# Attention on one Trainium2 core: score tiles in the order 7 6 5 4 sample 0 1 2 3, value products by whole key rows

## The chip, the cores and the metric

The kernel runs on one core of a Trainium2 chip. The time is device microseconds of one launch, the median of three runs. The engines are PE (TensorE; its weight loads stand as PEld in the profile), DVE (VectorE), ACT (ScalarE), POOL (GpSimd) and SP (SyncE, which issues the DMAs). Each works through its own queue in program order and waits on semaphores.

## The reference

One inference step of a two-layer encoder. Layer 0 mixes by multi-head latent attention, block-causal over 64-frame chunks; layer 1 by forgetting attention with four key heads for sixteen query heads. Each layer ends with a SwiGLU feed-forward of width 2816 and a gated embedding. There are 1024 prompt frames, and 32 sample frames that also read 256 cached rows. What matters here is, per head and per block of 128 queries:

```python
pr = jax.nn.softmax(sc, axis=-1).astype(v.dtype)
return jnp.einsum('bhqs,bshd->bqhd', pr, v)
```

Query block i of the prompt needs the keys of blocks 0 to i; the sample needs 288 keys. All of it is float32 to the caller; the kernel carries operands as a high and a low float32r part and adds the products.

## The kernel before

Both layers call one attention, sixteen heads each, in a loop over pairs of heads (L1323 on PE, L1917 on ACT, L2578 on DVE, L1026 on POOL). A head is nine **steps**, one score tile each, in the order of ORDER (L178): tile i is query block i against its (i + 1) x 128 keys, tile 8 is the sample.

A **score tile** goes through the engines so: PE makes the scores in PSUM (`scores`, banks 0 to 3 by S_BANK, L204); DVE takes the negated maximum (`neg_max`, L2585); ACT the exponential with row sums (`exps`, L1936), which frees the banks; DVE the reciprocal (`invert`, L2593, one step later); POOL multiplies the probabilities by it (`normalise`, L1034).

The probabilities then pass through PE in **chunks** of up to four 128 x 128 blocks (CHUNKS, L196). A chunk is transposed into PSUM bank 4 or 5 (`turn`, L1382), copied to a high part by ACT (`hi`, L1945) and a low part by DVE (`lo`, L2598), and multiplied by the values (`pv`, L1406), two chunks behind its transposes. A **run** (RUNS, L183) is a set of query tiles whose chunks go together; before, the runs are (6, 7), (8,), (4, 5), (0, 1), (2, 3), and a product takes two neighbouring blocks, the same key block for two tiles, 256 columns. RUN_STEPS (L184) says at which step each of a head's eleven chunks is turned; a number of 9 or more lies in the steps of the next head. A run's first chunk waits on PE for POOL to have normalised the run's last tile (`turn_waits`, L1367).

At each step the engines issue in this order, which is written out by hand (`pair`, L1419, L1954, L2618):

- PE: the step's scores, then for each chunk of the step its transposes and the products of the chunk two before;
- ACT: the first chunk's high part, the output's high part if one is due (L1952), the exponential of the step's tile, then the second chunk's high part;
- DVE: the step's maximum, the reciprocal of the step before, then for each chunk its low part and the sums of an output that is due (`out_low`, L2616, and `out_partial`, L2608).

Scores wait until the exponential of the last tile in the same banks is done (`banks_before`); an exponential waits until that tile's probabilities of the head before are transposed (`last_turn`); transposes wait until the low part two chunks before is taken out of the same bank. The outputs of tiles 4 to 7 gather in bank 7, those of 0 to 3 and of the sample in bank 6; `part_needed` makes a run's first product wait until the output before it is out of the bank. SP loads the queries and keys of the head after next when a head's scores are done and its values when its products are done (L745 to L749).

Of the kernel before, what the change touches and what calls it, by code (L numbers as in the profile page):

```python
# [7 lines left out]

# [1 line left out]

# [9 lines left out]
P = 128  # L22
# [152 lines left out]

ORDER = [7, 6, 8, 0, 5, 4, 1, 2, 3]  # L178
STEPS = len(ORDER)
PAIR = 2 * STEPS  # L180
TURN_SLOTS = 4
PV_LAG, OUT_LAG, LOW_LAG = 2, 2, 4
RUNS = [(6, 7), (8,), (4, 5), (0, 1), (2, 3)]  # L183
RUN_STEPS = [5, 6, 6, 7, 8, 9, 10, 11, 12, 12, 13]  # L184
DRAIN = 5


def blocks_of(run):

    if run == (8,):  # L190
        return [(k, 8) for k in range(3)]
    a, b = run
    return [(k, t) for k in range(b) for t in (a, b)] + [(b, b)]


CHUNKS = []  # L196
for _run in RUNS:
    _all = blocks_of(_run)
    CHUNKS += [(_run, _all[_k:_k + 4], _k == 0, _k + 4 >= len(_all)) for _k in range(0, len(_all), 4)]
HC = len(CHUNKS)  # L200
assert HC == len(RUN_STEPS)
KEYS = [(_i + 1) * P for _i in range(8)] + [DEC + PAST]

S_BANK = {7: 0, 6: 2, 8: 0, 0: 1, 5: 2, 4: 0, 1: 2, 2: 3, 3: 2}  # L204
PROB_AT = {_i: sum(KEYS[:_i]) for _i in range(9)}

OUT_PARTS = [(8,), (4, 5, 6, 7), (0, 1, 2, 3)]
# [1 line left out]
PART_OF = {_i: _p for _p, _t in enumerate(OUT_PARTS) for _i in _t}  # L209
# [12 lines left out]
def part_needed(run, hp):  # L222

    if run == (8,):
        return 3 * (hp - 1) + PART_OF[0] + 1
    if run == (0, 1):
        return 3 * hp + PART_OF[8] + 1
    return 3 * (hp - 1) + PART_OF[7] + 1 if run == (6, 7) else None


def chunk(c):
# [82 lines left out]
def build_program(nc, io):  # L314
    with ExitStack() as ctx:
# [22 lines left out]
        krh, x = at("rope_key_hi", [P, TK], F32R, up_h + 2 * TK * 4)  # L338
        assert x <= n_off + KD * T * 4
        krl, x = at("rope_key_lo", [P, TK], F32R, up_l + 2 * TK * 4)  # L340
# [53 lines left out]
        wsum, x = at("weight_sums", [P, 2, HW], F32, ffn_end)  # L394
        assert x <= ffn_end + 4 * NB * TB
        part, x = at("seven_parts", [P, 2, TB], F32, ffn_end + 4 * NB * TB)
# [30 lines left out]
        for b in range(2):  # L427
            for tiles, name, shape in ((qh, "q_hi", [P, T]), (ql, "q_lo", [P, T]), (kh, "k_hi", [P, TK]),
                                       (kl, "k_lo", [P, TK]), (vv, "v_both", [P, KT, 2, VD])):
                tile, o = at(f"{name}{b}", shape, F32R, o)  # L430
# [775 lines left out]
        def _(pe):  # L1206
# [92 lines left out]
            for half in range(2):  # L1299
                pe.wait_ge(w_rdy[half], USED["uv"][half] + 1)  # L1300
                for kt in range(KT):
                    g = GROUP0["uv"] + half * KT + kt
                    rows = min(P, TK - kt * P)
                    bank_free(g)
                    for k in range(2):
                        c = slice(kt * P, kt * P + rows)
                        bh, bl = wcols(half, k * 512, 512)
                        mm = three(ps[0:rows, bank(g), :], cvh[:, k, c], cvl[:, k, c], bh, bl, k == 0, k == 1)
# [3 lines left out]
            for u, rope in enumerate(UQ_UNITS):  # L1312
                pe.wait_ge(w_rdy[u % 2], u // 2 + USED["uq"][u % 2] + 1)
                for n in range(6):
                    m, b = (n % 2, n // 2) if rope else (n // NB, n % NB)
                    g = GROUP0["uq"] + 6 * u + n
                    pe.wait_ge(lin_ev, g - (LBANKS - 1))
                    for k in range(4):
                        ah, al = wcols(u % 2, (m * 4 + k) * P, P)
                        mm = three(ps[:, bank(g), 0:TB], ah, al, nh[:, k, cols_of(b)], nl[:, k, cols_of(b)], k == 0, k == 3)  # L1320
                    mm.then_inc(lin_rd, 1)

            def attn_pe(layer):  # L1323
# [63 lines left out]
                def pv(i, c, first):  # L1387

                    run, of, begins, ends = chunk(c)
                    hp = c // HC  # L1390
                    if begins:

                        need = part_needed(run, hp)
                        if need is not None and not (first and need <= 0):
                            pe.wait_ge(at_olo, i * 6 + (3 * layer * H + need))
                    if c % HC == 0 and not (first and c == 0):
                        pe.wait_ge(at_v[hp % 2], (i + (-1 if c < 0 else 0)) * (16 * V_DMAS) + v_ready(layer, 1))
                    pe.wait_ge(at_lo, i * (2 * HC) + (base_c + c + 1))

                    def products(kt, j, n, tile, kr, M):  # L1400
                        halves = vv[hp % 2][0:kr, kt if tile < 8 else 8 + kt, :, :].rearrange("p x d -> p (x d)")
                        q0 = tile % 4 * P if tile < 8 else 0
                        out = ps[:, 6 + tile // 4 if tile < 8 else 6, q0:q0 + (n - 1) * P + M]
                        for h, buf in enumerate((pth, ptl)):
                            p = buf[0:kr, turn_slot(c), j:j + n, 0:M]
                            mm = nc.tensor.matmul(out, halves, p.rearrange("p t q -> p (t q)") if n > 1 else p[:, 0, :],  # L1406
                                                  start=kt == 0 and h == 0, stop=ends and j + n == len(of) and h == 1)
                        return mm

                    if run == (8,):  # L1410
                        for j, (kt, tile) in enumerate(of):
                            mm = products(kt, j, 1, tile, P if kt < 2 else DEC, DEC)
                    else:
                        for j in range(0, len(of), 2):
                            kt, tile = of[j]
                            mm = products(kt, j, min(2, len(of) - j), tile, P, P)
                    mm.then_inc(at_pv, 1)

                def pair(i, first, drain=False):  # L1419
# [290 lines left out]
            for tt in range(9):  # L1710
                rows = min(P, T - tt * P)
                mm = nc.tensor.matmul(ps[0:rows, 6, tt:tt + 1], sums["s4"][:, tt * P:tt * P + rows], ones[:, 0:1],
                                      start=True, stop=True)
# [4 lines left out]
            for tt in range(9):  # L1718
                g = GROUP0["vb"] + tt
                rows = min(P, T - tt * P)  # L1720
                bank_free(g)
                for k in range(KD):
                    bh, bl = wcols(1 + k // 4, (k % 4) * KVH * HD, KVH * HD)
                    c = slice(tt * P, tt * P + rows)
                    mm = three(ps[0:rows, bank(g), 0:KVH * HD], nh[:, k, c], nl[:, k, c], bh, bl, k == 0, k == KD - 1)
                mm.then_inc(lin_rd, 1)
            with pe.Fori(0, 4) as i:
                for s in range(2):
                    pe.wait_ge(w_rdy[s], i + (USED["qb"][s] + 1))
                    for b in range(NB):  # L1730
                        n = GROUP0["qb"] + s * NB + b
                        pe.wait_ge(lin_ev, i * 6 + (n - (LBANKS - 1)))
                        for k in range(KD):
                            ah, al = wcols(s, k * P, P)
                            mm = three(ps[:, bank(n), 0:TB], ah, al, nh[:, k, cols_of(b)], nl[:, k, cols_of(b)],
                                       k == 0, k == KD - 1)
# [1529 lines left out]
```

## Time and profile before

| | |
|---|---|
| median of 3 runs | 3078.17 us (3077.83 to 3079.18) |
| the profiled execution | 3077.48 us, span 3075.7 us, mean granted clock 0.971 |
| PE busy | 2912.2 us (95%), 18226 matmuls |
| DVE, ACT, POOL busy | 2020.0 us (66%), 1247.8 us (41%), 1620.5 us (53%) |
| attention, layer 0 and layer 1 | about 261 to 550 us and 1760 to 2045 us of the span |

Busy shares are means over stages with different limits, so the stretches of the attention are read by themselves. A matmul's recorded duration includes its way through the array: two start closer together than one lasts.

### The profile page before, as it was taken

What the parts mean: (1) busy time and instruction counts of PE and PEld (TensorE: products, weight loads), DVE (VectorE), ACT (ScalarE), POOL (GpSimd) and SP (SyncE); (2) the same over time, 40 slices, a digit from 0 to 9 for tenths busy, and PEclk for the clock granted to TensorE, in tenths of its full rate; (3) what the DMA queues carried; (4) which work ended last, traced back from release to release, by engine and by line L of the source; (5) the groups of instructions that cost most, each with busy time, mean ns of one, the idle gap of its engine ahead of it and who ended that gap; (6) DMA issues with size and microseconds to landing.
All of it is one profiled execution on the core that took longest, in us unless ns stands there. A gap on an engine that the chain in (4) does not pass through costs nothing.

```text
span 3075.7 us, 55101 instructions
## 1 busy us (share of the span) xinstructions
PE 2912.2 (95%) x18226; PEld 2799.1 (91%) x18226; DVE 2020.0 (66%) x3893; ACT 1247.8 (41%) x2651; POOL 1620.5 (53%) x1239
## 2 busy tenths in 40 slices
PE   7899999989999999998989899999899999999987
PEld 7888888988999999998878888889899999999887
DVE  4646998366666666667575489964766666666775
ACT  4225777244322322225352177753522232232452
POOL 4223555566545545546454455554754554554663
PEclk9999999999999999998999999999899999999999
DMA  3496554320111111112103566532211111111301
GB/s 117 154 321 208 126 126 93 118 84 35 44 59 41 45 57 41 49 65 102 49 15 140 171 155 152 134 82 71 82 43 60 42 44 58 41 48 55 129 32 57
DMA packets 174144, 272.58 MB, mean 89 GB/s; under 512 B 96128, under 2 KB 122256, under 8 KB 173520
## 3 DMA queue, kind: packets, MB, share of 16 engines
q1 hardware_dynamic: 174032, 271.11, 29.0%
q8 instruction: 67, 1.10, 0.1%
q14 instruction: 45, 0.37, 0.0%
HBM read 201.32 MB, written 69.87 MB: 88 GB/s over the span
## 4 chain that ended last, share of the span: by engine, by line
PE 62%; issue 14%; POOL 12%; DVE 7%; ACT 2%; DMA 2%; SPq 1%; POOLq 0%; DVEq 0%; ACTq 0%
PE ps L1558 27%; PE ps L1209 10%; PE ps L1211 10%; PE ps L1210 10%; POOL probs L1034 8%; PE ps L1498 2%; DVE sublayer_out L2408 1%; DVE act_lo L2423 1%; PE ps L1230 1%; POOL pre_sums L991 1%; PE ps L1244 1%; DVE pre_sums L2384 1%; DVE post_sums L2384 1%; DMA kA_lo<-stage_lo 1%; DVE stage_lo L2507 1%
## 5 line engine op out<-in xcount | busy, mean ns | idle before, releaser
L2661 DVE TENSOR_TENSOR sublayer_out<-ps,sublayer_out 128x352 f32<-128x352 f32 x1008 | 527.2, 524 | 477.6 <-PE ps L1211 474.5
L1209 PE MATMUL ps<-act_hi,weight_hi 128*128 128x352 f32 (+2 forms) x1344 | 457.9, 341 | 31.2 <-DVE weight_lo L2452 11.5
L1034 POOL TENSOR_TENSOR probs<-probs,row_inv 128x1024 f32<-128x1024 f32 (+8 forms) x288 | 312.2, 1094 | 287.3 <-DVE row_inv L2593 287.0
L1210 PE MATMUL ps<-act_lo,weight_hi 128*128 128x352 f32 (+2 forms) x1344 | 444.0, 330 | 0.0
L1211 PE MATMUL ps<-act_hi,weight_lo 128*128 128x352 f32 (+2 forms) x1344 | 443.9, 330 | 0.0
L1558 PE MATMUL ps<-act_hi,weight_lo 128*128 128x352 f32 x1280 | 413.8, 323 | 0.0
L1558 PE MATMUL ps<-act_hi,weight_hi 128*128 128x352 f32 x1280 | 413.3, 323 | 0.0
L1558 PE MATMUL ps<-act_lo,weight_hi 128*128 128x352 f32 x1280 | 412.9, 323 | 0.0
L969 POOL TENSOR_TENSOR weight_lo<-weight_raw,weight_hi 128x1024 fp32r<-128x1024 f32 x111 | 274.1, 2469 | 220.4 <-ACT weight_hi L1983 203.3
L1112 POOL TENSOR_TENSOR weight_lo<-weight_raw,weight_hi 128x512 fp32r<-128x512 f32 x160 | 205.1, 1292 | 248.3 <-ACT weight_hi L2066 248.3
L1209 PEld LDWEIGHTS ps<-act_hi,weight_hi 128*128 128x128 f32 (+2 forms) x1344 | 259.5, 193 | 40.2 <-issue 24.3
L1210 PEld LDWEIGHTS ps<-act_lo,weight_hi 128*128 128x128 f32 (+2 forms) x1344 | 259.8, 193 | 5.5 <-issue 1.3
L1211 PEld LDWEIGHTS ps<-act_hi,weight_lo 128*128 128x128 f32 (+2 forms) x1344 | 258.8, 193 | 2.6
L955 POOL TENSOR_TENSOR weight_hi<-weight_raw,ones 128x1024 fp32r<-128x1024 f32 x55 | 107.8, 1960 | 270.3 <-PE ps L1211 211.2
L1558 PE MATMUL ps<-token_sums,weight_hi 128*128 128x352 f32 x960 | 245.8, 323 | 0.0
L1936 ACT ACTIVATE probs<-ps,neg_max 128x1024 f32<-128x1024 f32 (+8 forms) x288 | 205.3, 713 | 95.7 <-DVE neg_max L2585 94.6
L1112 POOL TENSOR_TENSOR weight_lo<-weight_sums,weight_hi 128x512 fp32r<-128x512 f32 x160 | 207.9, 1300 | 65.8 <-ACT weight_hi L2066 65.8
L1558 PEld LDWEIGHTS ps<-act_hi,weight_lo 128*128 128x128 f32 x1280 | 241.1, 188 | 0.0
L1558 PEld LDWEIGHTS ps<-act_lo,weight_hi 128*128 128x128 f32 x1280 | 241.0, 188 | 0.0
L1558 PEld LDWEIGHTS ps<-act_hi,weight_hi 128*128 128x128 f32 x1280 | 240.6, 188 | 0.0
L2066 ACT ACTIVATE weight_hi<-weight_raw 128x512 fp32r<-128x512 f32 x160 | 101.3, 633 | 337.3 <-PE ps L1558 337.3
L2598 DVE TENSOR_TENSOR probs_t_lo<-ps,probs_t_hi 128x512 fp32r<-128x512 f32 (+3 forms) x384 | 210.7, 556 | 37.6 <-ACT probs_t_hi L1945 32.1
(223 smaller groups left out, 7533.3 us busy)
## 6 DMA issues: line engine op xcount, KB each, us to landing
weight_raw<-units SPq DMA_DIRECT2D x199, 512.0 KB, 3.7
k_hi<-kB_hi SPq DMA_DIRECT2D x32, 328.0 KB
residual_kept<-residual SPq DMA_DIRECT2D x6, 1408.0 KB, 7.1
residual<-residual_kept SPq DMA_DIRECT2D x6, 1408.0 KB, 10.5
kA_hi<-stage_hi SPq DMA_DIRECT2D x8, 656.0 KB, 3.0
kA_lo<-stage_lo SPq DMA_DIRECT2D x8, 656.0 KB, 4.7
k_hi<-kA_hi SPq DMA_DIRECT2D x16, 328.0 KB
k_lo<-kA_lo SPq DMA_DIRECT2D x16, 328.0 KB
```

Source lines behind the costliest of these rows:

```text
L955: pool.tensor_tensor(wh[:, slot, :], wraw[:, slot, :], ones[:, 0:1].to_broadcast((P, UW)), ALU.mult).then_inc(w_hi[slot], 1)
L969: pool.tensor_tensor(wl[:, slot, :], wraw[:, slot, :], wh[:, slot, :].bitcast(F32), ALU.subtract).then_inc(w_rdy[slot], 1)
L1034: pool.tensor_tensor(p, p, rinv[0:M, k:k + 1].to_broadcast((M, KEYS[tile])), ALU.mult).then_inc(at_p, 1)
L1112: pool.tensor_tensor(weight_block(wl, j), block_source(j), weight_block(wh, j).bitcast(F32), ALU.subtract).then_inc(sem_, 1)
L1209: nc.tensor.matmul(out, ah, bh, start=first, stop=False)
L1210: nc.tensor.matmul(out, ah, bl, start=False, stop=False)
L1211: return nc.tensor.matmul(out, al, bh, start=False, stop=last)
L1558: mm = nc.tensor.matmul(ps[:, bank, 0:TB], a, x_, start=start and i == 0 and pas == 0, stop=stop and end, skip_group_check=onto)
L1936: nc.scalar.activation(pr[0:M, PROB_AT[tile]:PROB_AT[tile] + KEYS[tile]], score_tile(tile), ACT.Exp, bias=nmx[0:M, k:k + 1], accum_out=rsu ...
L2066: nc.scalar.activation(weight_block(wh, j), block_source(j), ACT.Copy).then_inc(sem_, 1)
L2598: last = V.tensor_tensor(dst, src, hi.bitcast(F32), ALU.subtract)
L2661: V.tensor_tensor(y[:, m, c], src, y[:, m, c], ALU.add).then_inc(f_acc, 1)
```

## The change

ORDER becomes 7 6 5 4 8 0 1 2 3 and the runs (4, 5, 6, 7), (8,) and (0, 1, 2, 3). A chunk is one key row: one key block for every tile of the run that sees it, four blocks down to three, and the last two rows (two blocks and one) together. There are still eleven chunks per head, six of four blocks, four of three, and the sample's. The products group by key row, so that one goes over up to four tiles, 512 columns. RUN_STEPS has two chunks at each of the steps 6, 7, 8 and 9, one at 10, 11 and 12, and none at steps 4 and 5 of a head; the sample's chunk stands fifth, at step 8. S_BANK gives tile 5 the banks of tile 7 and tile 4 those of 6. The two conditions of `part_needed` follow the new runs.

```diff
--- before.py
+++ after.py
@@ -8,6 +8,7 @@
 
 
 
+import itertools
 from contextlib import ExitStack
 
 import concourse.bass as bass
@@ -175,33 +176,40 @@
 
 
 
-ORDER = [7, 6, 8, 0, 5, 4, 1, 2, 3]
+ORDER = [7, 6, 5, 4, 8, 0, 1, 2, 3]
 STEPS = len(ORDER)
 PAIR = 2 * STEPS
 TURN_SLOTS = 4
 PV_LAG, OUT_LAG, LOW_LAG = 2, 2, 4
-RUNS = [(6, 7), (8,), (4, 5), (0, 1), (2, 3)]
-RUN_STEPS = [5, 6, 6, 7, 8, 9, 10, 11, 12, 12, 13]
+RUNS = [(4, 5, 6, 7), (8,), (0, 1, 2, 3)]
+RUN_STEPS = [6, 6, 7, 7, 8, 8, 9, 9, 10, 11, 12]
 DRAIN = 5
 
 
-def blocks_of(run):
+def chunks_of(run):
 
     if run == (8,):
-        return [(k, 8) for k in range(3)]
-    a, b = run
-    return [(k, t) for k in range(b) for t in (a, b)] + [(b, b)]
-
-
-CHUNKS = []
-for _run in RUNS:
-    _all = blocks_of(_run)
-    CHUNKS += [(_run, _all[_k:_k + 4], _k == 0, _k + 4 >= len(_all)) for _k in range(0, len(_all), 4)]
+        return [[(k, 8) for k in range(3)]]
+    rows = [[(k, t) for t in run if t >= k] for k in range(run[-1] + 1)]
+    if len(run) == 2:
+        every = sum(rows, [])
+        return [every[k:k + 4] for k in range(0, len(every), 4)]
+    return rows[:-2] + [rows[-2] + rows[-1]]
+
+
+def flagged(run):
+
+    every = chunks_of(run)
+    return [(run, x, k == 0, k == len(every) - 1) for k, x in enumerate(every)]
+
+
+_wide, _sample, _narrow = [flagged(_run) for _run in RUNS]
+CHUNKS = _wide[:4] + _sample + _wide[4:] + _narrow
 HC = len(CHUNKS)
 assert HC == len(RUN_STEPS)
 KEYS = [(_i + 1) * P for _i in range(8)] + [DEC + PAST]
 
-S_BANK = {7: 0, 6: 2, 8: 0, 0: 1, 5: 2, 4: 0, 1: 2, 2: 3, 3: 2}
+S_BANK = {7: 0, 6: 2, 5: 0, 4: 2, 8: 0, 0: 1, 1: 0, 2: 1, 3: 2}
 PROB_AT = {_i: sum(KEYS[:_i]) for _i in range(9)}
 
 OUT_PARTS = [(8,), (4, 5, 6, 7), (0, 1, 2, 3)]
@@ -223,9 +231,9 @@
 
     if run == (8,):
         return 3 * (hp - 1) + PART_OF[0] + 1
-    if run == (0, 1):
+    if run == (0, 1, 2, 3):
         return 3 * hp + PART_OF[8] + 1
-    return 3 * (hp - 1) + PART_OF[7] + 1 if run == (6, 7) else None
+    return 3 * (hp - 1) + PART_OF[7] + 1 if run == (4, 5, 6, 7) else None
 
 
 def chunk(c):
@@ -1411,9 +1419,9 @@
                         for j, (kt, tile) in enumerate(of):
                             mm = products(kt, j, 1, tile, P if kt < 2 else DEC, DEC)
                     else:
-                        for j in range(0, len(of), 2):
-                            kt, tile = of[j]
-                            mm = products(kt, j, min(2, len(of) - j), tile, P, P)
+                        for kt, row in itertools.groupby(enumerate(of), lambda x: x[1][0]):
+                            row = list(row)
+                            mm = products(kt, row[0][0], len(row), row[0][1][1], P, P)
                     mm.then_inc(at_pv, 1)
 
                 def pair(i, first, drain=False):
```

## Rows read from the trace of the kernel before

**Rows 1.** Stretches, one pair each: length, PE, PEld, DVE, ACT, POOL, clock, DMA.

```profile
368.83:404.51 35.68, 34.99 (x250) 31.26 (x249) 32.14 (x73) 26.96 (x67) 19.52 (x18) 1.00 0.53 120
1866.83:1901.47 34.64, 32.95 (x242) 29.20 (x240) 31.90 (x73) 26.56 (x67) 19.52 (x18) 1.00 0.64 146
```

**Rows 2.** Waits in that pair of layer 0: total us, times, longest.

```profile
POOL probs L1034 <- DVE row_inv L2593: 16.2, 14, 2.7
...
DVE probs_t_lo L2598 <- ACT probs_t_hi L1945: 1.7, 4, 0.8
...
DVE neg_max L2585 <- PE ps L1211: 0.8, 3, 0.3
```

**Rows 3.** Timeline, PE in layer 0: start us, duration us, instruction.

```profile
405.15 0.28 PE L1406 MATMUL ps<-probs_t_lo,v_both 128*128 128x256 f32 x1
...
405.27 0.28 PE L1406 MATMUL ps<-probs_t_hi,v_both 128*128 128x256 f32 x1
...
408.03 0.39 PE L1210 MATMUL ps<-k_lo,q_hi 104*128 104x512 f32 x1
...
408.26 0.39 PE L1211 MATMUL ps<-k_hi,q_lo 104*128 104x512 f32 x1
```

**Rows 4.** Timeline around one 1024-key score tile: the engines' hand-offs.

```profile
400.95 0.60 PE L1382 MATMUL ps<-ident,probs 128*128 128x128 f32 x4
401.15 1.23 DVE L2585 TENSOR_REDUCE neg_max<-ps 128x1 f32<-128x1024 f32 x1 [0.31 <-PE ps L1211]
...
401.67 0.60 ACT L1945 ACTIVATE probs_t_hi<-ps 128x512 fp32r<-128x512 f32 x1 [0.30 <-PE ps L1382]
...
402.29 0.15 DVE L2593 RECIPROCAL row_inv<-row_sum 128x1 f32<-128x1 f32 x1
...
402.36 0.67 DVE L2598 TENSOR_TENSOR probs_t_lo<-ps,probs_t_hi 128x512 fp32r<-128x512 f32 x1
...
402.49 1.12 ACT L1936 ACTIVATE probs<-ps,neg_max 128x1024 f32<-128x1024 f32 x1 [0.22 <-DVE neg_max L2585]
...
403.79 0.60 ACT L1945 ACTIVATE probs_t_hi<-ps 128x512 fp32r<-128x512 f32 x1
```

**Rows 5.** Groups by shape in the pair: DVE, ACT, POOL; total, mean ns, idle before.

```profile
L2598 DVE TENSOR_TENSOR probs_t_lo<-ps,probs_t_hi 128x512 fp32r<-128x512 f32 x13 | 8.9, 685 | 1.6 <-ACT probs_t_hi L1945 1.5
L2598 DVE TENSOR_TENSOR probs_t_lo<-ps,probs_t_hi 128x384 fp32r<-128x384 f32 x8 | 4.4, 548 | 0.4 <-ACT probs_t_hi L1945 0.2
...
L2585 DVE TENSOR_REDUCE neg_max<-ps 32x1 f32<-32x288 f32 x2 | 0.9, 446 | 0.1
...
L2598 DVE TENSOR_TENSOR probs_t_lo<-ps,probs_t_hi 128x64 fp32r<-128x64 f32 x2 | 0.4, 202 | 0.0
L2608 DVE TENSOR_TENSOR out_partial<-ps,act_hi 64x32 f32<-64x32 f32 x2 | 0.4, 196 | 0.1
...
L1945 ACT ACTIVATE probs_t_hi<-ps 128x512 fp32r<-128x512 f32 x12 | 7.1, 595 | 1.1 <-PE ps L1406 0.5 <-PE ps L1382 0.3
L1945 ACT ACTIVATE probs_t_hi<-ps 128x384 fp32r<-128x384 f32 x8 | 3.9, 482 | 2.0 <-PE ps L1382 1.4 <-PE ps L1406 0.6
...
L1936 ACT ACTIVATE probs<-ps,neg_max 128x640 f32<-128x640 f32 x2 | 1.6, 796 | 0.0
L1936 ACT ACTIVATE probs<-ps,neg_max 128x512 f32<-128x512 f32 x2 | 1.4, 689 | 1.8 <-DVE neg_max L2585 1.8
L1936 ACT ACTIVATE probs<-ps,neg_max 128x384 f32<-128x384 f32 x2 | 1.2, 582 | 1.6 <-DVE neg_max L2585 1.6
...
L1034 POOL TENSOR_TENSOR probs<-probs,row_inv 128x768 f32<-128x768 f32 x2 | 2.9, 1469 | 1.7 <-DVE row_inv L2593 1.7
L1034 POOL TENSOR_TENSOR probs<-probs,row_inv 128x640 f32<-128x640 f32 x2 | 2.5, 1257 | 1.1 <-DVE row_inv L2593 1.1
```

**Rows 6.** Stretches just before layer 1's attention and at its start.

```profile
1756.70:1760.10 3.40, 0.00 (x0) 0.00 (x0) 2.82 (x5) 1.78 (x2) 0.00 (x0) 1.00 0.96 348
1760.10:1773.70 13.60, 12.31 (x44) 10.17 (x45) 7.42 (x16) 7.01 (x17) 7.00 (x6) 0.50 0.86 244
```

## The prediction

> **What bounds the kernel now.** I read first the busy time by stretch, over one pair of heads in each layer's attention [rows 1]. The pair repeats with little change, eight times per layer, so the length of the stretch is the period: 35.68 us in layer 0 and 34.64 in layer 1, or 17.84 and 17.32 us per head. Two engines stand close to that: PE busy 34.99 and 32.95 us, DVE 32.14 and 31.90 (16.07 and 15.95 per head). ACT (27) and POOL (19.5) have room. Outside the two attentions the change touches nothing, so all of its effect is in these 32 head periods.
>
> Then I read who waited in the same pair [rows 2]. POOL's waits are those of an engine with room. DVE waited 1.7 us for ACT's high halves (probs_t_hi) and 0.8 us for PE. Its idle time is 35.68 - 32.14 = 3.54, so 1.0 us per pair, 0.5 per head, is small gaps. No row of PE waiting for POOL stands in that pair: every transpose finds its probabilities normalised. The order 7 6 8 0 5 4 1 2 3 with its run steps keeps four steps, with other chunks' work in them, between the last tile of a run and the run's first transpose.
>
> **The change, part by part.**
>
> *Wider products.* Before, the value products of a head are 46: 16 for tiles 6 and 7, 6 for the sample, 12 for 4 and 5, 4 for 0 and 1, 8 for 2 and 3. After, a key row is one product pair: 16 + 6 + 8 = 30. That takes away 16 matmuls and 16 weight loads per head, 512 of each in all; the columns stay the same. What does one matmul less save? Two 256-column products start 0.12 us apart, and two 512-column score products 0.23 [rows 3]. So one wide product costs what two narrow ones do, and the loads lie beside the columns. No row shows a 512-column value product; the ends are 0.23 (the score row) and 0.24 (two narrow ones), which makes 0.01 us per pair, nothing. Two single-block pairs (128 columns) per head go too, at most 0.1 us. I take 0.
>
> The Trainium skill, page "TensorE: Matmul & The Clock Gate", section "Back-to-back issue gap", says that in a stream of loads and matmuls a 512-column one takes about 131 ns and a 128-column one about 81. By that page a 256-column one lies between, and the six full key rows of a head would save 0.4 to 1.6 us as an estimate (4 x 81 - 2 x 131 ns per row to 4 x 131 - 2 x 131). The rows differ, and the measurement decides.
>
> *The order, and chunks bunched on wide tiles.* Counts and sizes of chunks (six of four blocks, four of three, the sample) stay, and so do DVE's, ACT's and POOL's instructions. What moves is when they stand in the in-order queues. At a step ACT does: high half of the first chunk, exponential of the step's tile, high half of the second chunk. DVE does: maximum of the step's tile, reciprocal of the one before, low half of the first chunk, low half of the second. So at a step with two chunks DVE's second low half waits for maximum, exponential and high half in turn. Before, the two-chunk steps carry tiles 0 and 1 (128 and 256 keys). After, they carry 1, 2, 3 and 7, and none stands at steps 4 and 5.
>
> The hand-offs [rows 4]: maximum's end (401.15 + 1.23) to exponential 0.11; exponential's start to the next high half 1.30 for 1.12 of work, so 0.18 past its end; high half's end to low half 0.09; first of four transposes to high half 0.72. A reciprocal occupies DVE 0.07, since the next piece starts that much later. DVE's holes per head, each the chain less what DVE can do meanwhile (durations from [rows 5]):
> A, step 0, tile 7 with chunks 6 and 7: 0.11 + 1.30 + 0.48 (high half, three blocks) + 0.09 = 1.98; meanwhile a reciprocal 0.07, low half 0.55, the sample's partial 0.20. Hole 1.16.
> B, step 8, tile 3 with the sample and chunk 5: 0.11 + 0.69 + 0.18 + 0.60 + 0.09 = 1.67; meanwhile 0.07 and two short low halves, 0.20 each at most. Hole 1.20.
> C, step 7, tile 2 with chunks 2 and 3: 0.11 + 0.58 + 0.18 + 0.60 + 0.09 = 1.56; meanwhile 0.07 + 0.69. Hole 0.80.
> D, steps 3 to 6: the first transpose of tiles 4 to 7 now needs tile 4, the score tile only three steps back, with no chunk at steps 4 and 5 to fill the time. Counted from the end of tile 4's maximum: reciprocal of tile 5 0.16 and hand-off 0.1, POOL's 768 columns 1.47 and 640 columns 1.26 in its queue (tile 4's own exponential, 0.11 + 0.80 + 0.18, and reciprocal end before its turn), hand-off 0.1, transposes to high half 0.72, high half 0.60, 0.09: 4.50. Meanwhile four reciprocals 0.28, a three-block low half 0.55, the sample's maximum 0.45, and tiles 0's and 1's, some 0.35 each as an estimate from the 288-key row; together 1.98. Hole 2.52. Behind this wait on PE stand the last two products of the head before and the scores of tiles 2 and 3; behind those, everything.
>
> The run of tiles 0 to 3 has two steps left, from 8 to 10. POOL's 512 columns (under the 1.26 of 640) start behind tile 7's maximum; DVE needs that chunk's low half only behind tile 6's maximum, over 1 us on. I add nothing: hole A covers it, and without that cover it would be some 0.4 us per head.
>
> Sum of the holes 5.68. DVE's period is its busy time, the gaps and the holes: 16.07 + 0.5 + 5.7 = 22.25 in layer 0, 15.95 + 0.5 + 5.7 = 22.1 in layer 1, that is 4.4 and 4.8 us longer per head, times 16 each: 70.6 + 76.8 = 147 us. DVE's own old waits (1.2 per head) are thereby replaced, not added. I bound the holes from both sides: if every reciprocal takes its recorded 0.15 instead, they shrink by some 0.6 (about 128 us in all); and no gain from the reorder can be larger than all of today's non-busy DVE time less the gaps, 1.3 us per head.
>
> *Score banks.* Tile 5 now takes tile 7's banks two steps later, 4 those of 6, 8 those of 5, 1 that of 8. PE so waits for exponentials at tiles 4, 8 and 1. I cost these at nothing: DVE, not PE, sets the pace there, and is itself behind. If that cover were gone, they would be some 1.5 us per head, inside the range.
>
> *Queues.* SP's key and value loads hang on the last scores of a head (step 8, as before) and on its last product (step 15 in both: chunk 10 leads its product by two chunks). They move nowhere within the head. The partial outputs keep their count; the wide run's moves to step 11, with its sum behind the first chunk of the next head.
>
> The profiled execution took 3077.48 us, 0.7 under the median of the runs: 3077.5 + 147 + 0.7 = 3225.
>
> **The rivals.**
>
> *The clock falls as well.* Steps 3 to 6 leave PE little but three small score tiles in some 6 us. The rows show what idling does: PE had 0.00 busy in 3.4 us before layer 1's attention, and the next 13.6 us ran at 0.50 of the clock [rows 6], the 1.2 GHz level. At half clock the four-transposes-to-high-half time grows by about 0.4, and the products and scores of steps 6 and 7 twice as long delay the next two high halves by about 1 us. If half of the heads fall, with 0.4 to 1.4 each, that is 6 to 22 us; if all, up to 45: 3231 to 3270, say 3250. Against it: PE's waits are split by scores, and none is 3.4 us long. The same page, section "Part 1: The HAM clock gate (the "warmup" mystery)", holds the throttled clock to be the default that activity lifts; [rows 6] agree.
>
> *Only the normalising wait counts.* If ACT and DVE catch up in D's hole, A to C overlap with it and only D is left, 2.5 less the 1.2 of old waits: 1.3 us times 32, 3119. For it: D leaves ACT idle too. Against: A, B and C come after D, in an order that the queues force.
>
> *PE stays the bound, and the change is faster.* The two engines' waits would have to shrink. Its place is DVE's queue: it decides where the holes add up to less than the 1.2 us per head waited now. Then DVE's busy time and gaps, 16.6 and 16.45, are the floor whatever the products cost: 1.24 and 0.87 less per head, times 16, or 34 us: 3044. For it: two score tiles no longer stand between the wide run's. Against: hole A alone is that long.
>
> *It does nothing that shows.* The products fall by 512 but DVE paces both orders alike: 3078. Against it speak the same holes.
>
> **How the numbers follow.** Chances: the forecast 0.52, the clock 0.28, the normalising wait alone 0.12, faster 0.05, nothing 0.03. The range takes in the first two and reaches more than half the way to the third: 3160 (2.6 us per head) to 3285 (5 us per head, and the clock down in every head). About 0.2% (6 us) is what a measurement of this kernel can tell from no change. Faster 0.05, within it 0.03, slower 0.92.
>
> **What would show it.** Right: a pair takes about 44 us in both layers; DVE's busy share in attention falls from 90% to about 73%, with its idle time ended by ACT's high halves; PE's transposes wait for POOL once per head, some 2 us; PE's matmuls are 512 fewer, and 512-column value products start 0.23 apart. Wrong: PE's idle time stays under 1 us per head; or a pair takes 38 us with only the one wait on POOL; or the granted clock is 0.50 over long parts of attention, with matmuls twice as far apart.

## The result, and the profile after

The kernel after takes 3208.47 us (median of 4 runs, 3202.9 to 3209.56), against 3078.0 for the kernel before beside it: a ratio of 1.0423, 95% interval 1.0409 to 1.0436. It is slower by 130 us, 17 us less than forecast. The profiled execution took 3202.9 us, 125.4 more than the one of before.

The page after, its busy times and the groups in which DVE and PE have the most new idle time (total and mean, then idle time ahead and what ended it), and the first of these groups on the page before:

```profile
PE 2949.7 (92%) x17714; PEld 2797.9 (87%) x17714; DVE 2025.4 (63%) x3893; ACT 1250.0 (39%) x2651; POOL 1619.6 (51%) x1239
...
L2606 DVE TENSOR_TENSOR probs_t_lo<-ps,probs_t_hi 128x512 fp32r<-128x512 f32 (+3 forms) x384 | 210.5, 555 | 142.9 <-ACT probs_t_hi L1953 141.2
...
L1390 PE MATMUL ps<-ident,probs 128*128 128x128 f32 (+2 forms) x1248 | 219.7, 300 | 40.1 <-POOL probs L1042 33.1
```

```profile
L2598 DVE TENSOR_TENSOR probs_t_lo<-ps,probs_t_hi 128x512 fp32r<-128x512 f32 (+3 forms) x384 | 210.7, 556 | 37.6 <-ACT probs_t_hi L1945 32.1
```

PE does 512 matmuls less and DVE the same work as before. What is new is idle time: DVE's low halves wait 141 us for ACT's high halves, where they waited 32, and transposes wait 33 us for POOL, where they waited 0.5. POOL idles more, too, but has room. (The lines of the attention stand 8 further down: the low half L2598 is L2606 here.)

Stretches, one pair in each layer, as in [rows 1] (length, PE, PEld, DVE, ACT, POOL, clock, DMA):

```profile
351.24:394.22 42.98, 36.86 (x217) 30.51 (x216) 32.36 (x73) 27.05 (x67) 19.36 (x18) 0.96 0.44 100
...
1951.87:1995.95 44.08, 37.14 (x211) 31.28 (x210) 32.37 (x73) 27.06 (x67) 19.36 (x18) 0.88 0.49 112
```

A pair takes 43 to 44 us, where it took 35.68 and 34.64. DVE is busy for 32.4 us of it, about as before: 75% and 73%, where it was 90% and 92%. The granted clock is below 1.00, which it was not before.

Waits in the next pair of layer 0, as in [rows 2] (total us, times, longest):

```profile
DVE probs_t_lo L2606 <- ACT probs_t_hi L1953: 8.6, 8, 2.1
...
PE ps L1217 <- ACT probs L1944: 3.6, 4, 1.7
...
PE ps L1390 <- POOL probs L1042: 1.7, 3, 0.8
```

DVE's wait for high halves grew from 1.7 to 8.6 us; and PE now waits 3.6 us for exponentials and 1.7 us for POOL. The timeline of one head whose clock stays up shows where (start, duration, instruction, idle time ahead):

```profile
347.27 0.48 PE L1414 MATMUL ps<-probs_t_hi,v_both 128*128 128x512 f32 x1
...
347.58 0.40 PE L1414 MATMUL ps<-probs_t_lo,v_both 128*128 128x512 f32 x1
...
347.82 0.39 PE L1217 MATMUL ps<-k_hi,q_hi 104*128 104x512 f32 x1
...
347.92 1.12 ACT L1944 ACTIVATE probs<-ps,neg_max 128x1024 f32<-128x1024 f32 x1 [0.55 <-DVE neg_max L2593]
...
349.02 0.48 ACT L1953 ACTIVATE probs_t_hi<-ps 128x384 fp32r<-128x384 f32 x1
...
349.54 0.56 DVE L2606 TENSOR_TENSOR probs_t_lo<-ps,probs_t_hi 128x384 fp32r<-128x384 f32 x1 [0.98 <-ACT probs_t_hi L1953]
...
356.87 0.39 PE L1217 MATMUL ps<-k_hi,q_hi 104*128 104x256 f32 x1 [1.71 <-ACT probs L1944]
...
357.53 0.42 DVE L2593 TENSOR_REDUCE neg_max<-ps 128x1 f32<-128x256 f32 x1 [0.45 <-PE ps L1219]
...
358.27 0.66 PE L1390 MATMUL ps<-ident,probs 128*128 128x128 f32 x4 [0.78 <-POOL probs L1042]
...
359.67 0.69 DVE L2606 TENSOR_TENSOR probs_t_lo<-ps,probs_t_hi 128x512 fp32r<-128x512 f32 x1 [1.65 <-ACT probs_t_hi L1953]
...
364.34 0.69 DVE L2606 TENSOR_TENSOR probs_t_lo<-ps,probs_t_hi 128x512 fp32r<-128x512 f32 x1 [0.44 <-ACT probs_t_hi L1953]
...
367.80 0.69 DVE L2606 TENSOR_TENSOR probs_t_lo<-ps,probs_t_hi 128x512 fp32r<-128x512 f32 x1 [0.93 <-ACT probs_t_hi L1953]
```

The four holes of the prediction stand there one by one: A 0.98 (at 349.54), C 0.44 (364.34), B 0.93 (367.80), and D in three pieces, 0.45 and 1.65 and one of 0.31 (at 356.93, not shown): 4.76 us in this head. PE's first idle time in D is for the sample's exponential (1.71, tile 1's banks), its second for the normalising (0.78).

DVE's marks cut a head into **three stretches**: from the start of tile 7's maximum to the end of tile 4's; from there to the wide run's first transposes (the normalising wait); from there to the next tile 7's maximum. Two heads with the clock at full, and one without:

```profile
346.59:355.19 8.60, 8.21 (x51) 6.71 (x50) 7.43 (x15) 6.29 (x13) 4.62 (x3) 1.00 0.48 116
355.19:358.27 3.08, 0.62 (x3) 0.42 (x4) 2.01 (x8) 1.81 (x6) 2.81 (x3) 1.00 0.00 0
358.27:368.40 10.13, 9.49 (x58) 7.53 (x58) 7.11 (x14) 5.89 (x15) 2.28 (x4) 1.00 0.59 145
...
411.88:420.10 8.22, 7.70 (x49) 6.49 (x48) 7.14 (x17) 5.68 (x13) 4.57 (x3) 1.00 0.46 105
420.10:423.05 2.95, 0.83 (x5) 0.49 (x4) 1.91 (x9) 1.80 (x6) 2.80 (x3) 1.00 0.00 0
423.05:432.61 9.56, 9.11 (x56) 7.30 (x56) 6.56 (x14) 5.43 (x15) 2.29 (x4) 1.00 0.60 145
...
389.57:398.17 8.60, 8.33 (x54) 7.04 (x52) 7.43 (x15) 6.43 (x13) 4.62 (x3) 1.00 0.57 121
398.17:401.25 3.08, 0.62 (x3) 0.42 (x4) 2.01 (x8) 1.81 (x6) 2.81 (x3) 0.92 0.00 0
401.25:411.88 10.63, 10.56 (x58) 8.88 (x58) 7.11 (x14) 6.01 (x15) 2.28 (x4) 0.86 0.52 122
```

Heads of the first two kinds, 21.81 and 20.73 us, take turns, in both layers: a pair at full clock is 42.54. The third head shows what the clock takes: the first two stretches keep their length to 0.01 us, and the third is 0.50 us longer than in the first head. Behind each layer's first head, 14 heads in each layer have marks at both ends; in 21 of these 28 the clock fell, and took up to 0.98 us of a third stretch.

So the 125 us can be put together. Six pairs of each layer average 43.22 and 43.60 us; before they were 35.67 and 34.65. At full clock the 16 pairs cost (42.54 - 35.67) x 8 + (42.54 - 34.65) x 8 = 118 us; the clock adds (0.68 + 1.06) x 8 = 14. The sum, 132, is some 7 too much. Most of that stands at the end of each layer's attention: from the sixteenth head's first mark to the next layer's first mark, or to the end of the program, the kernel after takes only 0.9 and 1.7 us more, where half of a pair's growth would be 3.8 and 4.5.

### The profile page after: what moved, and what is told of

Its sections match the earlier page's. It is cut to its first block, busy times and chain, and to the rows that moved or that the text cites. A ratio compares the mean times of both kernels' runs of the same rounds, so it can differ in the third digit from the quotient of the medians.

```text
span 3201.1 us, 54027 instructions
## 1 busy us (share of the span) xinstructions
PE 2949.7 (92%) x17714; PEld 2797.9 (87%) x17714; DVE 2025.4 (63%) x3893; ACT 1250.0 (39%) x2651; POOL 1619.6 (51%) x1239
## 4 chain that ended last, share of the span: by engine, by line
PE 62%; issue 17%; POOL 11%; DVE 6%; ACT 2%; DMA 2%; SPq 1%; POOLq 0%; DVEq 0%; ACTq 0%
PE ps L1566 26%; PE ps L1217 11%; PE ps L1219 11%; PE ps L1218 10%; POOL probs L1042 8%; PE ps L1506 2%; POOL pre_sums L999 1%; DVE sublayer_out L2416 1%; PE ps L1238 1%; PE ps L1252 1%; DMA kA_lo<-stage_lo 1%; DVE pre_sums L2392 1%; DVE act_lo L2431 1%; POOL post_sums L999 1%; DMA weight_raw<-units 1%
## 5 line engine op out<-in xcount | busy, mean ns | idle before, releaser
L2606 DVE TENSOR_TENSOR probs_t_lo<-ps,probs_t_hi 128x512 fp32r<-128x512 f32 (+3 forms) x384 | 210.5, 555 | 142.9 <-ACT probs_t_hi L1953 141.2
L1390 PE MATMUL ps<-ident,probs 128*128 128x128 f32 (+2 forms) x1248 | 219.7, 300 | 40.1 <-POOL probs L1042 33.1
L1953 ACT ACTIVATE probs_t_hi<-ps 128x512 fp32r<-128x512 f32 (+3 forms) x384 | 185.0, 492 | 146.1 <-PE ps L1390 141.8
```

What stands on the lines that cost most here:

```text
L1390: mm = nc.tensor.transpose(ps[0:kr, 4 + c % 2, j * P:j * P + M], pr[0:M, PROB_AT[tile] + kt * P:PROB_AT[tile] + kt * P + kr], ident[0:M, 0:M])
L1953: last = nc.scalar.activation(dst, src, ACT.Copy)
L2606: last = V.tensor_tensor(dst, src, hi.bitcast(F32), ALU.subtract)
```

## The experiments

The theory to be tested: a head is the three stretches in a row, each with its own holes, and the holes come from where chunks stand in ACT's and DVE's queues; the products' width does nothing. Rivals: the products' form has a cost or a gain of its own, only the normalising wait counts, or the clock is most of it. All ratios are to the kernel before.

### Products of at most 256 columns

The first key row of a run keeps its 512 columns.

```diff
-  mm = products(kt, row[0][0], len(row), row[0][1][1], P, P)
+  step = 2 if kt else 4
+  for x in range(0, len(row), step):
+      mm = products(kt, row[x][0], min(step, len(row) - x), row[x][1][1], P, P)
```

> The changed kernel with value products of at most two blocks (256 columns) in every key row but the first. Queue theory (DVE waits in line behind ACT's exponentials and behind the normalising; PE has over 4 us per head to spare): no difference, 3200 to 3215 us. Rival, the width of the products matters: if a 512-column product costs less than two of 256, slower by at least 0.5 us per head, 3224 or more; if it costs more, 3192 or less.

Measured: 3214.66 us (3208.52 to 3218.18), ratio 1.0452 (1.0432 to 1.0472), whose interval overlaps the one of after. A head at full clock, with 384 more matmuls in the program:

```profile
346.25:354.85 8.60, 8.33 (x55) 6.94 (x54) 7.43 (x15) 6.33 (x13) 4.62 (x3) 1.00 0.46 105
354.85:357.93 3.08, 0.62 (x4) 0.43 (x4) 2.01 (x8) 1.81 (x6) 2.81 (x3) 1.00 0.00 0
357.93:368.06 10.13, 9.61 (x66) 8.05 (x66) 7.11 (x15) 5.87 (x15) 2.28 (x4) 1.00 0.59 143
```

All three stretches are those of after, to 0.01 us. At full clock the width is worth nothing here, either way; PE has idle time in each of these stretches, so what a product costs PE itself is read from where the products start, further down. The 6 us between the medians lie at the edge of what the intervals tell apart. Whether the added matmuls cost something in heads in which the clock fell (third stretches of up to 11.39 us, 11.11 in after) is not shown.

### The exponential last at a two-chunk step

ACT makes both high halves first, so that DVE's second low half no longer waits behind maximum and exponential.

```diff
                             if c >= OUT_LAG or not first:
                                 outs(i, c - OUT_LAG)
-                            while todo:
-                                exps(i, todo.pop(), first)
                         while todo:
                             exps(i, todo.pop(), first)
```

> The changed kernel with ACT's order at a two-chunk step turned: both high halves, then the exponential. Queue theory: DVE's low half of the second chunk no longer waits for an exponential, holes A, B and C (1.0, 0.9 and 0.45 us per head in the changed kernel's trace) go, the exponentials come about 0.5 us later: 1.0 to 2.3 us less per head, 3135 to 3177 us. Rival, only the normalising wait counts: 3208 or slower by the later exponentials, up to 3225.

Measured: 3179.67 us (3174.98 to 3180.6), 1.034 (1.0323 to 1.0357): 29 us faster than after, 3 beyond the theory's bound. A full-clock head in layer 0, of the 20.73 kind, and in layer 1 the first stretch of one:

```profile
322.25:330.37 8.12, 8.12 (x56) 7.25 (x54) 7.34 (x16) 6.26 (x13) 4.57 (x3) 1.00 0.54 132
330.37:333.32 2.95, 0.74 (x5) 0.42 (x4) 1.91 (x9) 1.81 (x6) 2.80 (x3) 1.00 0.00 0
333.32:342.09 8.77, 8.52 (x51) 6.78 (x52) 6.55 (x15) 5.46 (x14) 2.29 (x4) 1.00 0.54 128
...
1910.97:1918.62 7.65, 7.65 (x53) 6.50 (x51) 7.26 (x16) 6.08 (x13) 4.61 (x4) 1.00 0.84 189
```

The third stretch, with holes B and C, falls from 9.56 to 8.77; the second stays; the first gains only 0.10 in layer 0 (8.22 to 8.12) and 0.57 in layer 1, since PE is now busy through all of it. And the waits in twelve heads of layer 0's attention say the same, first of this kernel, then of after:

```profile
DVE probs_t_lo L2604 <- ACT probs_t_hi L1953: 28.4, 32, 2.1
...
DVE neg_max L2591 <- PE ps L1219: 19.6, 36, 0.8
```

```profile
DVE probs_t_lo L2606 <- ACT probs_t_hi L1953: 50.9, 51, 2.1
...
DVE neg_max L2593 <- PE ps L1219: 5.8, 12, 0.5
```

DVE's wait for high halves is 28.4 us, where after has 50.9, and the maxima wait 19.6 us for scores, where it was 5.8. A hole taken away uncovers PE. The clock falls in more heads, too: in layer 0 the steady ones but this take 20.6 to 22.6 us.

The same edit alone in the kernel **before**:

> The kernel before with ACT's order at a two-chunk step turned: both high halves, then the exponential. Its two-chunk steps carry the tiles 0 and 1, whose exponentials are short. Queue theory: nothing to win there, 3070 to 3084 us. If it is faster than that, the kernel before has such holes too.

Measured: 3075.74 us, 0.9995 (0.9986 to 1.0004), pairs of 35.66 and 34.63. Where the two-chunk steps stand at the tiles with 128 and 256 keys, the order costs nothing.

### Two chunks at a step with a longer exponential, in the kernel before

```diff
-RUN_STEPS = [5, 6, 6, 7, 8, 9, 10, 11, 12, 12, 13]
+RUN_STEPS = [5, 6, 6, 7, 8, 9, 9, 10, 11, 12, 13]
```

One of the two-chunk steps moves from tile 0's to tile 7's.

> The kernel before, its order and runs kept, with run steps 5 6 6 7 8 9 9 10 11 12 13: the second two-chunk step stands at tile 7 (step 9) and not at tile 0 (step 12). Queue theory: a hole like A appears, 0.5 to 1.0 us per head: 3093 to 3110 us. Rival, only the normalising wait counts: it is not touched, 3072 to 3084 us.

Measured: 3094.23 us (3091.54 to 3096.65), 1.0057 (1.0042 to 1.0072); a pair takes 36.55 and 36.13 us, 0.44 and 0.74 more per head. At tile 7's step the second low half now reads

```profile
390.43 0.69 DVE L2598 TENSOR_TENSOR probs_t_lo<-ps,probs_t_hi 128x512 fp32r<-128x512 f32 x1 [1.10 <-ACT probs_t_hi L1945]
```

As expected: a two-chunk step at tile 7 brings hole A without any other part of the change, and with the clock at full. It costs less than its 1.10 us (1.18 in the head behind), because two of DVE's waits in the kernel before go with it: tile 6's maximum waited 0.24 and 0.23 us for scores (403.27 and 421.56 there), and the second low half at tile 0's step 0.80 and 0.46 (408.64 and 426.39).

### One chunk at step 9

```diff
-RUN_STEPS = [6, 6, 7, 7, 8, 8, 9, 9, 10, 11, 12]
+RUN_STEPS = [6, 6, 6, 7, 7, 8, 8, 9, 10, 11, 12]
```

> The changed kernel with run steps 6 6 6 7 7 8 8 9 10 11 12: one chunk at step 9 beside tile 7, the sample's chunk second at step 7, a three-block chunk second at step 8. Queue theory: hole A (1.0) goes, B falls from 0.9 to about 0.5 and C from 0.45 to about 0.25, 1.6 us per head: 3155 us, 3140 to 3175. Rival, only the normalising wait counts: 3200 to 3215.

Measured: 3216.77 us (3215.49 to 3217.76), 1.0459 (1.0442 to 1.0477). The theory's expectation failed. A full-clock head:

```profile
350.96:359.33 8.37, 7.26 (x47) 5.98 (x45) 7.01 (x12) 5.74 (x11) 4.62 (x3) 1.00 0.54 122
359.33:362.41 3.08, 0.86 (x7) 0.52 (x5) 2.02 (x8) 1.81 (x6) 2.81 (x3) 1.00 0.00 0
362.41:372.91 10.50, 9.96 (x60) 8.01 (x61) 7.68 (x17) 6.03 (x16) 2.28 (x4) 1.00 0.48 110
```

Hole A is gone, but the first stretch gained 0.23 and the third lost 0.37: the chunk and the sample's products now stand on PE ahead of tile 7's scores, and DVE waits for those instead. Its maxima in layer 0, where after has 5.8 us:

```profile
DVE neg_max L2593 <- PE ps L1219: 15.2, 31, 0.8
```

And at tile 6's step the low half of the narrow run's first chunk waits 0.89 us (355.03), since that chunk's transposes wait 0.69 us for POOL (353.63). In after, hole A covers this wait, as the prediction said. The clock fell in more heads, too, in 25 of 28. What was wrong in the expectation: that a hole's length is the gain from removing it.

### Half the normalising of tiles 4 and 5

This kernel leaves out the second half of the normalising of the probabilities of tiles 4 and 5, so that POOL is done sooner.

```diff
-  p = pr[0:M, PROB_AT[tile]:PROB_AT[tile] + KEYS[tile]]
+  n = KEYS[tile] // 2 if tile in (4, 5) else KEYS[tile]
+  p = pr[0:M, PROB_AT[tile]:PROB_AT[tile] + n]
```

> The changed kernel, with POOL normalising only the first half of the keys of tiles 4 and 5; the other half of their probabilities is left unnormalised. It takes about 1.2 us out of the chain from tile 4's maximum to the run's first transpose (1.47 + 1.26 to about 0.83 + 0.71). Theory (hole D on the path beside A, B and C): 1.2 us less per head, some of the clock's cost as well: 3150 to 3172 us. Rival, the holes at two-chunk steps alone set the pace: 3200 to 3215.

Measured: 3165.69 us (3162.76 to 3165.98), 1.0291 (1.0274 to 1.0308). A full-clock head:

```profile
504.57:513.16 8.59, 8.20 (x50) 6.70 (x50) 7.42 (x15) 6.28 (x13) 4.61 (x3) 1.00 0.39 87
513.16:515.29 2.13, 0.45 (x3) 0.41 (x4) 1.52 (x7) 1.81 (x6) 1.67 (x3) 1.00 0.00 0
515.29:525.43 10.14, 9.51 (x60) 7.51 (x58) 7.61 (x16) 5.87 (x15) 2.34 (x4) 1.00 0.58 143
```

As expected: the second stretch is shorter by 0.95 and the others stay, so hole D adds to them. Over 32 heads that is 30 of the 43 us gained. The clock fell in 6 of 28 heads, where it was 21 in after, which is worth up to 14 us.

### More work for PE, the same result

Tile 0's scores are computed five times over (PE's loop over score pieces, L1351), so that PE has work about the wait:

```diff
+  again = 4 if i == 0 else 0
   while c < k1:
...
+      if again:
+          again -= 1
+          continue
       c += w
```

> The changed kernel with the scores of tile 0 computed five times into the same bank (the first four are overwritten by the same numbers), some 1.1 us more PE work per head at the place where PE waits longest. Theory with the clock: PE's idle stretch is filled, the granted clock stays up in most heads, and the kernel gets faster in spite of more work, 3192 to 3204 us. Rival, the clock costs nothing here: 3206 to 3220 us.

Measured: 3204.57 us (3198.52 to 3208.13), 1.0408 (1.0394 to 1.0422). With 4 x 32 more score tiles it is no slower, and in its profile 15 of 28 heads run at full clock, where after has 7. But its pairs average 43.04 and 43.45 us, 43.22 and 43.60 in after, which makes only some 2.6 us over 16 pairs. The time falls between the two expectations, and its interval overlaps that of after: how much of the clock's 14 us could be won in this way stays open.

### The sample and the small tiles later

The narrow run's last two tiles go ahead of the sample: 7 6 5 4 3 2 8 0 1 (banks and output steps follow).

```diff
-ORDER = [7, 6, 5, 4, 8, 0, 1, 2, 3]
+ORDER = [7, 6, 5, 4, 3, 2, 8, 0, 1]
```

> The changed kernel with the score order 7 6 5 4 3 2 sample 0 1, same chunks and run steps: tiles 3 and 2 fill the time between tile 4 and the run's first transposes, and the two-chunk steps 6, 7, 8 carry the sample, 0 and 1. Queue theory: D loses some 0.4 us, B 0.25, C 0.2: 3170 to 3190 us. Rival, only the normalising wait counts: D alone, 3195. If score banks set the pace: 3208 or slower.

Measured: 3190.37 us (3187.88 to 3192.88), 1.0364 (1.0348 to 1.038), just above what was expected. Full-clock heads of layer 0 are 8.75 + 3.08 + 9.80 and 8.37 + 2.96 + 9.22: the two-chunk steps at shorter exponentials save 0.34 in the third stretch (0.72 in layer 1, with 9.41 and 8.83), and the first grows by 0.15. The part about D failed: the second stretch is as long as in after, though PE is busy for 1.30 us of it, where it was 0.62. And the rival, by which D alone would have shrunk, fails with it.

### The narrow run's chunks in the normalising wait

```diff
-RUN_STEPS = [6, 6, 7, 7, 8, 8, 9, 9, 10, 11, 12]
-DRAIN = 5
+RUN_STEPS = [6, 6, 7, 7, 8, 8, 9, 9, 12, 13, 14]
+DRAIN = 6
```

> The changed kernel with run steps 6 6 7 7 8 8 9 9 12 13 14: the three chunks of tiles 0 to 3 move from steps 1, 2, 3 of the next head to 3, 4, 5, behind tile 4's maximum. Theory (a head is three stretches in a row: from tile 7's maximum to tile 4's, the wait for the normalising, the wide run's chunks): some 1.5 us of low halves leave the first stretch, where DVE sets the pace, and fill the wait, where it is idle; PE idles less there, so the clock stays up: 1.5 to 1.9 us less per head, 3148 to 3165 us. Rival, the wait grows by what is put into it (low halves ahead of tile 4's reciprocal): 3190 to 3210.

Measured: 3231.68 us (3223.1 to 3234.23), 1.0505 (1.0487 to 1.0522), slower than after: a miss for the theory and for the rival. Two heads, one at full clock (layer 0) and one not (layer 1), and from the first of them PE's and DVE's waits at tile 4:

```profile
478.49:499.78 21.29, 18.12 (x112) 14.53 (x111) 16.53 (x37) 13.89 (x34) 9.76 (x9) 1.00 0.47 104
...
1867.18:1891.48 24.30, 20.64 (x105) 16.96 (x104) 16.73 (x37) 13.52 (x34) 9.79 (x9) 0.79 0.46 104
```

```profile
484.18 0.50 PE L1217 MATMUL ps<-k_hi,q_hi 104*128 104x512 f32 x1 [1.79 <-ACT probs L1944]
...
485.47 0.82 DVE L2593 TENSOR_REDUCE neg_max<-ps 128x1 f32<-128x640 f32 x1 [1.05 <-PE ps L1219]
```

At full clock the pair is 20.51 + 21.29 = 41.80, 0.74 less than after, or 0.37 a head, where 1.5 to 1.9 were expected; and the clock fell in 25 of 28 heads, which took 21.3 to 24.3 us. With no chunks left at those steps, PE waits 1.79 us for tile 6's exponential before tile 4's scores, DVE's maximum of tile 4 waits 1.05 for those, and PE so idles ahead of the normalising wait, too.

With **redundant products** on top, the first 512 columns of tile 5's scores computed twice (`again = 1 if i == 5 else 0`, the rest as in the diff above):

> The kernel with the narrow chunks at steps 12, 13, 14, and the first 512 columns of tile 5's scores computed twice into the same bank (0.7 us more PE work per head, in the 1.8 us that PE idles before tile 4's scores; the head in which the clock does not fall takes 20.5 to 21.3 us there against 22.9 to 24.3 where it does). Theory (that kernel lost to the changed one by the clock alone): the clock stays up in most heads, and it is faster with more work, 3180 to 3212 us, below the 3232 of its twin and near or below the changed kernel's 3208. Rival (the score banks or the order cost it): 3226 to 3250.

Measured: 3213.9 us (3207.29 to 3223.04), 1.0439 (1.0423 to 1.0455): 18 us faster with more work. Layer 0's attention and layer 1's, of this kernel,

```profile
322.00:560.00 238.00, 213.08 (x1265) 170.01 (x1264) 183.58 (x411) 152.17 (x376) 109.45 (x102) 1.00 0.47 107
1856.22:2112.00 255.78, 221.87 (x1166) 184.34 (x1165) 178.71 (x397) 148.24 (x363) 107.38 (x99) 0.83 0.47 107
```

and layer 0's of the one without them:

```profile
322.00:560.00 238.00, 208.07 (x1162) 169.66 (x1163) 173.13 (x389) 144.65 (x356) 106.58 (x98) 0.92 0.43 97
```

In layer 0 the clock stays at 1.00, every steady head takes 20.50 to 21.31 us, and DVE finishes 411 instructions in the same 238 us, where it was 389. In layer 1 the clock still fell (0.83, and 0.87 without). So the clock's part is shown in layer 0 alone, and not for the whole time: the two profiled executions, the slowest of this kernel and the fastest of the other, took 3223 us each. The medians are 18 us apart, and their intervals apart, too.

With **the exponential last** (the diff further up) in place of the redundant products:

> The same with ACT's exponential behind both high halves at a two-chunk step. If the stretches add up, the third one falls by 0.8 us per head as it did alone, and the first by 0.1 to 0.6: 3110 to 3140 us. If PE's own work sets the third stretch, no more than 0.3 us per head: 3140 to 3160.

Measured: 3143.97 us (3142.3 to 3147.51), 1.0221 (1.0204 to 1.0238), the fastest version with wide products. The number lies in the second part of the expectation, but the third stretch does what the first part says: at full clock in layer 0 it falls by 0.80 and 0.95 us (9.56 to 8.76, 10.13 to 9.18). Against that stand a second stretch that is 0.21 and 0.32 us longer than in after, and in layer 1 a clock that fell in 6 of 14 heads. A head in layer 0:

```profile
342.05:349.61 7.56, 6.56 (x40) 5.41 (x39) 5.61 (x11) 4.72 (x10) 4.19 (x3) 1.00 0.61 144
349.61:353.01 3.40, 2.69 (x21) 2.23 (x20) 2.95 (x8) 3.05 (x8) 3.06 (x3) 1.00 0.00 0
353.01:362.19 9.18, 8.64 (x53) 6.67 (x52) 8.10 (x20) 6.12 (x16) 2.50 (x4) 1.00 0.57 127
```

The wait is no shorter, but PE works through 2.69 us of its 3.40 and DVE through 2.95; the work has left the first stretch, and the clock held in all of layer 0's steady heads. That is the mechanism that the old order had: other chunks in the normalising wait.

With the other order of tiles added, and the narrow chunks one step earlier (banks, output steps and DRAIN follow):

```diff
-ORDER = [7, 6, 5, 4, 8, 0, 1, 2, 3]
-RUN_STEPS = [6, 6, 7, 7, 8, 8, 9, 9, 12, 13, 14]
+ORDER = [7, 6, 5, 4, 3, 2, 8, 0, 1]
+RUN_STEPS = [6, 6, 7, 7, 8, 8, 9, 9, 11, 12, 13]
```

> Both, and the score order 7 6 5 4 3 2 sample 0 1, narrow chunks at steps 11, 12, 13: the third stretch shorter by another 0.3 to 0.7 us per head, as with that order alone: 3090 to 3130 us. Whether wide key rows can be had at the time of the kernel before (3078) is what it tells; if it stays above 3100, DVE's idle time in the normalising wait is the price of runs of four tiles.

Measured: 3182.21 us (3180.07 to 3194.35), 1.0354 (1.033 to 1.0378). A miss. Full-clock heads of layer 0 take 20.93 (7.55 + 3.71 + 9.67), where the other tile order has 19.47 (7.55 + 3.16 + 8.76): the order that gained 18 us on after loses 38 here. The trace shows where the third stretch's part stands: tile 1 is now last and holds a bank that the next tile 7's scores need. With its exponential behind both high halves, PE waits 0.67 us for it (343.60), and DVE's maximum of tile 7 waits 1.48 us for PE (345.30); it waits 0.53 in the kernel above (381.65), and 0.53 with this order on after (324.65), where the exponential stands ahead of the second high half. The second stretch's 0.55 was not followed. No version with whole key rows is as fast as the kernel before.

## Why the prediction was right, and where its sizes were off

**Sign, size and mechanism held.** 3208 against 3225, within the range; the forecast's case, holes in DVE's time with unchanged work, is what the trace shows, and the kernel before shows hole A alone when given it. That the number came so close is in part luck: two sizes were off in opposite directions, the holes and the clock.

**Wide products: right.** The step costed them at nothing. Two 512-column products start 0.31 us apart behind transposes, and the next score 0.24 us behind the second (347.27, 347.58, 347.82 above): 0.55. In the kernel before, four narrow ones from 404.95 on start 0.20 and then 0.12 us apart, two of them in [rows 3], and the next score 0.12 us behind the last: 0.56. So one wide product is about two narrow ones, and narrowing them leaves a head at full clock the same to 0.01 us. The figure of the Trainium skill (page "TensorE: Matmul & The Clock Gate", section "Back-to-back issue gap"), 131 ns for 512 columns, is not what this stream shows; the measurement decides.

**Holes: each real, each sized too large.** Predicted and measured, per head: A 1.16 and 0.98, B 1.20 and 0.93, C 0.80 and 0.44, D 2.52 and 2.41; 5.68 and 4.76 in sum. The term that was mis-sized is the hand-off, not the work. The prediction took a high half to begin 0.18 us past the exponential's end, from [rows 4]. Here the one of hole A begins at 349.02, when the exponential of 347.92 has 0.02 of its 1.12 left: the term is nothing. The row that was read, at 403.79, came 0.72 us behind its transposes' start, which is that hand-off's own length: it waited for PE, not for ACT. The transposes in the kernel before:

```profile
403.07 0.60 PE L1382 MATMUL ps<-ident,probs 128*128 128x128 f32 x4
```

The rest in B and C is the two hand-offs beside it, in C 0.03 each for 0.11 and 0.09. D's chain came out as counted, 4.48 us (355.19 to 359.67) for 4.50; DVE did 0.09 more meanwhile. That makes 0.92 too much per head, 29 us over 32 heads. That the miss was only 17 is owed to the next point. One of the signs that the prediction listed was off as well: PE's transposes wait 0.78 us for POOL in this head and 33 us over all 32, about 1 each, and not some 2, because PE has already stood 1.71 us for the sample's exponential.

**The clock: a rival that came true in part.** It was a case of its own, with 0.4 to 1.4 us per fallen head and half of the heads. In fact it came on top of the forecast: in 21 of 28 heads, with up to 0.98 us each, 14 us in all. Its sign and place were right: it falls at the end of the wait or behind it and lengthens the third stretch, where PE is then busy for 10.56 us, and for 9.49 at full clock. PE's idle time is split by scores (1.71 and 0.78 us above), as the prediction said against this rival, and that did not save the clock. The Trainium skill (page "TensorE: Matmul & The Clock Gate", section "Part 1: The HAM clock gate (the "warmup" mystery)") holds that activity lifts the clock; layer 0 with redundant products agrees, with 1.00 where it was 0.92. Layer 1 of the same kernel does not, with 0.83 for 0.87. And [rows 6], which the prediction took as agreement, show the low level behind idle time but not what lifts it: PE was busy for 12.31 of those 13.60 us at 0.50.

**The normalising wait alone: wrong, as held.** A to C add to D: halving POOL's columns of tiles 4 and 5 moved the second stretch and no other, and moving ACT's exponential the third, and the first a little, and not the second.

**Score banks: covered, as held.** PE does wait for the sample's exponential (1.71 us); that lies within D. With the narrow run late the cover is gone: PE's 1.79 us ahead of tile 4's scores then cost DVE 1.05, within the 1.5 that the prediction named for this case.

**Not settled.** Why heads of 21.81 and 20.73 us take turns (18.3 and 17.4 in layer 0 before) was not tried. It is not the holes, which are 4.76 us in the first head above and 4.89 in the second. Both have the same 36 DVE instructions, but DVE is busy for 16.55 us in the first and 15.61 in the second, where 23 of them, and not 13, start before the one ahead has ended. Nor what decides in which head the clock falls: the first and the third head above have the same first and second stretch, and it fell in one of them.

## What to carry to other kernels

In queues worked in order, place two pieces of work at a step whose long operation in between is short, and keep work of an independent run between the last producer of a run and its first consumer: a wait that four steps with other chunks' work used to hide cost DVE 2.41 us a head here, when no chunk was left in it. A hole's length is not what removing it gains; read what stands next, here PE's scores, before costing the gain. Fewer and wider matmuls save nothing where the narrow ones already start in proportion to their columns, as here (0.12 us for 256, 0.23 to 0.24 for 512).

## What the runs showed that was not expected

Redundant matmuls made a kernel faster by its median: 3213.9 us with them, 3231.68 without. In layer 0 a pair took 41.8 us with them, at a clock of 1.00; without them heads took 20.5 to 23.9 us there, at 0.92. And heads with the same instructions differ by up to 1 us after the change, and by up to 3.1 us with the narrow run late (24.30 and 21.16 in layer 1 of the kernel with redundant products), with the granted clock. PE, which is not the bound at full clock (9.49 of 10.13 us busy in the third stretch), is it where the clock fell (10.56 of 10.63).
